# A two-layer decoder step on one core: per-request products of the decode rows in one 32-column strip instead of four, and the prompt's memory keys and values held in a ring slot instead of the arena

## The chip, the core and the metric

The kernel runs on one core of a Trainium2 chip. The time is that of the device, in microseconds (us), from the start of the execution to its end; three runs of the kernel before are given. The profile is that of one execution.

## What is computed

The reference is one inference step of two decoder layers for two groups: a prompt of 256 tokens, and 8 requests that decode one token each. Per layer: a mixer (differential attention beside a Mamba-2 scan), cross-attention to 256 memory tokens, and a feed-forward part (a dense SwiGLU in layer 0, two of eight experts in layer 1). Two places of it matter here, both for the 8 decoding requests, each of which has keys and values of its own:

```python
# differential attention of the decode rows: every request has its own 256 cached values
past_v = cache_attn_v[l, page_table].reshape(bs, past_len, ATT_HEADS, ATT_V_DIM)
...
return jnp.einsum('bhqk,bkhd->bqhd', a.astype(v.dtype), v)
# cross-attention: q (b, L, 4, 256) against mem_k, mem_v (b, 256, 4, 256)
s = jnp.einsum('bqhd,bkhd->bhqk', q, mem_k.astype(q.dtype),
               preferred_element_type=jnp.float32) * (MEM_HEAD_DIM ** -0.5)
p = jax.nn.softmax(s, axis=-1)
o = jnp.einsum('bhqk,bkhd->bqhd', p.astype(x.dtype), mem_v.astype(x.dtype))
```

For the prompt, memory keys and values are computed from `mem_prompt`, are outputs of the step, and are used by the prompt's cross-attention.

## The kernel before

All is float32. SP issues nearly all loads, in a fixed order, into a ring of 6 slots of 2 MB each (`ring`, `RING = 6`). The function `ring_chunks` lists the chunks in that order, each with the number of its DMAs and the event that frees its slot; chunk n may be issued only when chunk n-6 has been freed, and SP waits in order, so that a chunk that waits holds up every later one. In the stretch that matters the list is: K pages, `v`, `z`, `state`, `ckv 0` to `ckv 2`, `V 0` and `V 1` (cached attention values of 4 requests each, freed by the product `oS`), `ckv 3` (freed by `mkv 7`), `out 0`, `out 1`, `cq 0`, `cq 1`, `mK 0` to `mK 3` (memory keys of two requests each, read by VectorE and freed by `qsb`), `mV 0` to `mV 3` (memory values of two requests each, freed by `oV 1`), `co 0`, `co 1`, and then the feed-forward weights.

TensorE's program is one fixed order of named products, each of which takes the next of 8 PSUM banks in turn (`turns.open`) and announces that it is done (`full`); ScalarE ("A") or VectorE ("V") empties the bank. In each layer, around the change, the order is:

1. `attend(0)`: transposes `aT 0 0`, which ScalarE copies out, then the product `O 0`. Then `memory_part(5)`, 8 matmuls of 128 x 512 for the prompt's memory values.
2. `oS`: the decode rows' attention times their cached values, 16 matmuls.
3. `memory_part(6)`; `oSt`, one matmul that gathers the rows of `oS` by request; `attend(1)`: 8 transposes `aT 1 0` and `aT 1 1`, which ScalarE copies out, then `O 1`; `memory_part(7)`; the transposes `mixT` after the RMS norm; the output projection `m`.
4. `mkT` (transposes of the prompt's memory keys), the norm, `cq`, `cS` with VectorE's `memory_scores` between them, `cPT`, `cO` (the prompt's cross-attention output, from its memory values), `sPT`.
5. `oV 0` and `oV 1`: the decode rows' cross-attention output, 32 matmuls into two banks; `soT`, 8 small matmuls that gather and transpose by request; `co`, the projection; the norm; the feed-forward part.

ScalarE, for each `memory_part`, copies the bank to `mem_rows`, stores it by a DMA of its own queue, and before the next such copy waits until that store has landed (`mem_stored`). Its order there is `memory_part(5)`, `memory_part(6)`, the copies of `aT 1 0` and `aT 1 1`.

In `oS` and `oV` the stationary operand is a block of 32 columns of `own_rows` (128 x 32), laid out so that only the 4 columns of request b hold anything, in the place that b has among the 32. The moving operand is 128 x 512. Before the change request b = 4i + j writes the partitions 32j to 32j+32 of the bank, so four neighbouring matmuls address four different strips of 32 columns of the array:

```python
last = mm(bk[32 * j:32 * j + 32, :], own_rows[:, g, 32 * b:32 * b + 32], V4[:, j, g, :],
          i + g == 0, i + g == 2)
```

Each matmul of this kernel in float32 stands as two records in the profile, each with its weight load: the 16 matmuls of `oS` are 32 records, the 32 of `oV` are 64.

The prompt's memory keys and values lie, after they have been stored, in `mem_k` and `mem_v`, 1 MB each, in the arena. SP loads `mem_k` back once all eight stores have landed and `O 1` is done, between `mK 0` and `mK 1`; it loads `mem_v` once `m 7` is done, ahead of `mK 3`.

Of the kernel before, what the change touches and what calls it, by code (L numbers as in the profile page):

```python
# [32 lines left out]
P = 128  # L33
# [49 lines left out]
def constants():  # L83
# [17 lines left out]
    c[:8, C_REQT:C_REQT + 64] = c[:64, C_REQ:C_REQ + 8].T  # L101
    c[:, C_R32:C_R32 + 8] = (i[:, None] % 32 // 4) == np.arange(8)[None, :]
    c[:, C_H32:C_H32 + 4] = (i[:, None] % 4) == np.arange(4)[None, :]
    c[:, C_EPS] = EPS
# [35 lines left out]
class PsumTurns:  # L140
# [29 lines left out]
    def passed(self, eng, name):  # L170

        eng.wait_ge(self.full, self.index[name] + 1)
# [133 lines left out]
def ring_chunks():  # L306
# [3 lines left out]
    for l in range(L):  # L310
# [9 lines left out]
        c += [((l, "cq", i), 1, "pe", (l, "cq", 4 * i + 3)) for i in range(2)]  # L320
        c += [((l, "mK", i), 2, "v", (l, "qsb", 2 * i + 1, 1)) for i in range(4)]
        c += [((l, "mV", i), 2, "pe", (l, "oV", 1)) for i in range(4)]
# [62 lines left out]
def build(nc, a, outs, lots=SLOTS, always=False):  # L385
# [3 lines left out]
    with ExitStack() as ctx:  # L389
# [11 lines left out]
        def sem(name):  # L401
            return ctx.enter_context(nc.semaphore(name))
# [43 lines left out]
        def carve(n, at=None):  # L446
            if at is not None:
                used[0] = at
            o = used[0]
            used[0] += n  # L450
            assert used[0] <= ARENA, used[0]
            return arena[:, o:o + n]
# [46 lines left out]
        sP = carve(256)  # L499
        mem_v = carve(2 * 1024).rearrange("p (t n) -> p t n", t=2)  # L500
        mem_k = carve(2 * 1024, share).rearrange("p (t n) -> p t n", t=2)
        assert used[0] <= share + 8 * 256
        oT = SQ
# [54 lines left out]
        own_heads = own_rows[:].rearrange("p g (b x) -> p g b x", b=8)[:, :, :, 0:4]  # L558
        request_of = const[:, C_R32:C_R32 + 8]
        ident = const[:, C_ID:C_ID + P]  # L560
# [33 lines left out]
        conv_state_landed, stored, state_stored = sem("conv_state_landed"), sem("stored"), sem("state_stored")  # L594
        mem_stored, mem_k_landed, mem_v_landed = sem("mem_stored"), sem("mem_k_landed"), sem("mem_v_landed")
        dve_steps, act_steps, pool_steps = sem("dve_steps"), sem("act_steps"), sem("pool_steps")
# [62 lines left out]
        def _(sp):  # L659
# [36 lines left out]
            for l in range(L):  # L696
# [43 lines left out]
                request_pair("mK", 0)  # L740

                sp.wait_ge(mem_stored, 16 * 8 * (l + 1))
                passed(sp, (l, "O", 1))
                sp.dma_start(mem_k[:], o_mk[l, 0].rearrange("(t p) h d -> p t (h d)", p=P)).then_inc(mem_k_landed, 16)
                for i in range(1, 3):
                    request_pair("mK", i)

                passed(sp, (l, "m", 7))
                copied(sp, (l, "m", 0))
                sp.dma_start(mem_v[:], o_mv[l, 0].rearrange("(t p) h d -> p t (h d)", p=P)).then_inc(mem_v_landed, 16)  # L750
                request_pair("mK", 3)
                for i in range(4):
# [350 lines left out]
        def _(pe):  # L1103
# [12 lines left out]
            def slot(key):  # L1116
                return ring[:, rg.arrived(pe, key), :]
# [93 lines left out]
            for l in range(L):  # L1211
# [198 lines left out]
                copied(pe, (l, "pT"))  # L1410
                for i in range(2):
                    V4 = slot((l, "V", i)).rearrange("p (b g n) -> p b g n", b=4, g=2)
                    for g in range(2):
                        for j in range(4):
                            b = 4 * i + j
                            last = mm(bk[32 * j:32 * j + 32, :], own_rows[:, g, 32 * b:32 * b + 32], V4[:, j, g, :],
                                      i + g == 0, i + g == 2)
                full(last)
# [3 lines left out]
                copied(pe, (l, "oS"))  # L1422
                full(mm(bk[0:8, :], request_of, tmp[:, 0:512], True, True))
                attend(1)
# [5 lines left out]
                columns_of((l, "out", 1), (l, "m"), 4, mixT)  # L1430
                pe.wait_ge(mem_k_landed, 16 * (l + 1))
                for i in range(4):
                    bk = turns.open(pe, (l, "mkT", i))
                    for j in range(2):
                        for t in range(2):
                            last = tr(bk[:, j * 256 + t * P:j * 256 + (t + 1) * P],
                                      mem_k[:, t, (2 * i + j) * P:(2 * i + j + 1) * P], P)
                    full(last)
# [53 lines left out]
                copied(pe, (l, "cPT", 1, 1))  # L1492
                pe.wait_ge(mem_v_landed, 16 * (l + 1))
                for i in range(4):
                    bk = turns.open(pe, (l, "cO", i))
                    for d in range(2):
                        for kt in range(2):
                            last = mm(bk[:, d * 256:(d + 1) * 256],
                                      mem_v[:, kt, i * MD + d * P:i * MD + (d + 1) * P],
                                      cPT[:, kt, i, :], kt == 0, kt == 1)  # L1500
                    full(last)
# [7 lines left out]
                copied(pe, (l, "sPT"))  # L1509
                for n in range(2):  # L1510
                    V2 = [slot((l, "mV", 2 * n + i)).rearrange("p (b t n) -> p b t n", b=2, t=2) for i in range(2)]
                    for t in range(2):
                        for i in range(2):
                            for j in range(4):
                                b = 4 * n + j
                                last = mm(bks[i][32 * j:32 * j + 32, :], own_rows[:, t, 32 * b:32 * b + 32],
                                          V2[j // 2][:, j % 2, t, 512 * i:512 * (i + 1)], n + t == 0, n + t == 2)
                            if n + t == 2:
                                full(last)
# [4 lines left out]
                for m in range(8):  # L1524
                    last = mm(bk[:, m * 8:(m + 1) * 8], ctmp[:, m * P:(m + 1) * P], request_of, True, True)
                full(last)
# [510 lines left out]
        def _(dve):  # L2037
# [86 lines left out]
            for l in range(L):  # L2124
# [211 lines left out]
                def rms(t):  # L2336
# [23 lines left out]
                emptied_after((l, "oS"), V.tensor_tensor(  # L2360
                    tmp[:, 0:512].rearrange("p (h d) -> p h d", h=AH), bk[:].rearrange("p (h d) -> p h d", h=AH),
                    bc(const[:, C_H32:C_H32 + AH], [P, AH, DV], 2), ALU.mult))
                own = mix[0:8, 2, 0:512]
# [94 lines left out]
                for i in range(2):  # L2458
                    bk = take(dve, (l, "oV", i))
                    emptied_after((l, "oV", i), V.tensor_tensor(  # L2460
                        ctmp[:, 512 * i:512 * (i + 1)].rearrange("p (h d) -> p h d", h=2),
                        bk[:].rearrange("p (h d) -> p h d", h=2),
                        bc(const[:, C_H32 + 2 * i:C_H32 + 2 * i + 2], [P, 2, MD], 2), ALU.mult))
                bk = take(dve, (l, "soT"))
# [76 lines left out]
```

## Time and profile before

| | |
|---|---|
| three runs | 1974.16, 1975.9 and 1978.48 us, median 1975.9 us |
| the profiled execution | 1975.9 us, its span (first to last instruction) 1974.1 us |
| TensorE matmul (PE) busy | 1829.2 us, 93% of the span |
| TensorE weight load (PEld) busy | 1383.4 us |
| VectorE (DVE) busy | 1203.6 us |
| ScalarE (ACT) busy | 876.5 us |
| mean granted TensorE clock | 0.958 of full speed |

In the timelines a row is a run of instructions of one kind: its start, the time from the start of the first to the end of the last, the engine, the line, output from inputs, shapes and count; in brackets the idle time of the engine before it and what ended that. A product's real spacing is read from the start of its row to the start of the next. Matmuls are issued through a helper, so all of them have the line L1107 (transposes L1111), and they are told apart by their operands and shapes: `128*32 128x512` is a stationary operand of 128 rows and 32 columns against 512 moving columns.

### The profile page before, as it was taken

To read this page: it belongs to the slowest core of one execution; us is meant where nothing else is said; L and a number is where in the kernel's file an instruction comes from. 1 tells how busy PE (TensorE), PEld (TensorE's weight loads), DVE (VectorE), ACT (ScalarE), POOL (GpSimd) and SP (SyncE) were. 2 spreads that over 40 slices of the span, in tenths; PEclk is the share of its full clock that TensorE was granted. 3 is DMA by queue.
4 is the path that set the end of the run, shared out by engine and by line. 5 is a ranking of instruction groups with operands and counts; after the bars stand their busy time and mean duration, and the time that the engine had idled before them with its cause. 6 is when DMAs were issued, how large, how long until landed. Compare 5 with 4: busy or idle time off the path is not lost.

```text
span 1974.1 us, 24018 instructions
## 1 busy us (share of the span) xinstructions
PE 1829.2 (93%) x8672; PEld 1383.4 (70%) x8672; DVE 1203.6 (61%) x1660; ACT 876.5 (44%) x986; POOL 100.4 (5%) x113
## 2 busy tenths in 40 slices
PE   7989888779999998988887999999999999999995
PEld 3645476569998363547666788888888888888883
DVE  1456534435543185552523788879797979787882
ACT  1121402134443122232113766767676767676762
POOL 0530000000000242000000000000000000000000
PEclk9999989889999999999997999999999999999998
DMA  9455533665435343653472789898999989898940
GB/s 323 135 174 192 201 115 127 243 206 171 160 118 189 113 146 133 214 209 137 167 256 89 252 305 344 310 344 309 344 343 311 368 286 365 294 358 297 354 173 24
DMA packets 298978, 454.05 MB, mean 230 GB/s; under 512 B 10710, under 2 KB 213648, under 8 KB 298886
## 3 DMA queue, kind: packets, MB, share of 16 engines
q1 hardware_dynamic: 294022, 440.47, 65.5%
q0 software_dynamic: 2576, 8.38, 1.3%
q10 hardware_dynamic: 2304, 4.20, 0.6%
q8 instruction: 46, 0.75, 0.2%
q14 instruction: 30, 0.25, 0.0%
HBM read 440.77 MB, written 12.38 MB: 230 GB/s over the span
## 4 chain that ended last, share of the span: by engine, by line
PE 48%; DVE 1%; ACT 1%; issue 0%; DVEq 0%; POOL 0%
PE bank L1107 46%; PE bank L1111 2%; ACT xT L1715 0%; ACT L1710 0%; DVE R L2511 0%; ACT arena L1686 0%; DVE R L2066 0%; ACT SQ L1705 0%; DVE arena L2405 0%; DVE arena L2425 0%; POOL out L834 0%; DVE R L2074 0%; ACT stat L1708 0%; ACT stat L1710 0%; DVEq L2029 0%
## 5 line engine op out<-in xcount | busy, mean ns | idle before, releaser
L1972 DVE TENSOR_TENSOR ring_low<-ring,high 128x2048 fp32r<-128x2048 f32 x264 | 603.7, 2291 | 89.2 <-ACT high L1626 77.9
L1626 ACT ACTIVATE high<-ring 128x2048 fp32r<-128x2048 f32 x264 | 506.2, 1920 | 102.4 <-PE bank L1107 102.3
L1107 PE MATMUL bank<-high,xg_high 128*128 128x512 f32 x704 | 283.5, 403 | 1.8 <-DVE xg_low L1964 1.8
L1107 PE MATMUL bank<-ring_low,xg_high 128*128 128x512 f32 x704 | 275.8, 392 | 0.0
L1107 PE MATMUL bank<-high,xg_low 128*128 128x512 f32 x704 | 275.5, 391 | 0.0
L1107 PE MATMUL bank<-arena 128*128 128x128 f32 (+6 forms) x880 | 177.3, 352 | 15.2 <-ACT arena L1686 12.6
L1107 PE MATMUL bank<-ring,xT 128*128 128x512 f32 (+1 forms) x384 | 180.5, 628 | 6.9 <-ACT xT L1715 3.5
L1107 PEld LDWEIGHTS bank<-arena 128*128 128x128 f32 (+2 forms) x880 | 139.3, 205 | 55.5 <-issue 15.9
L1686 ACT ACTIVATE arena<-bank 128x512 f32<-128x512 f32 (+3 forms) x103 | 51.9, 531 | 283.8 <-PE bank L1107 199.2
L1107 PEld LDWEIGHTS bank<-ring_low,xg_high 128*128 128x128 f32 x704 | 132.6, 188 | 28.2
L1107 PEld LDWEIGHTS bank<-high,xg_high 128*128 128x128 f32 x704 | 132.7, 188 | 27.5 <-issue 2.1
L1107 PEld LDWEIGHTS bank<-high,xg_low 128*128 128x128 f32 x704 | 132.9, 189 | 25.4
L1107 PEld LDWEIGHTS bank<-ring,xT 128*128 128x128 f32 (+1 forms) x384 | 61.9, 165 | 116.6 <-issue 115.1
L1107 PE MATMUL bank<-high,he_high 128*128 128x512 f32 x352 | 138.3, 393 | 0.0
L1107 PE MATMUL bank<-ring_low,he_high 128*128 128x512 f32 x352 | 137.2, 390 | 0.0
L1107 PE MATMUL bank<-high,he_low 128*128 128x512 f32 x352 | 137.1, 389 | 0.0
L2475 DVE TENSOR_TENSOR ring_low<-ring,high 128x2048 fp32r<-128x2048 f32 (+1 forms) x34 | 75.8, 2230 | 96.3 <-ACT high L1693 96.2
L1107 PE MATMUL bank<-xT,ring 128*128 128x264 f32 x512 | 127.0, 407 | 6.9 <-ACT xT L1715 6.9
L1107 PE MATMUL bank<-SQ,ring 128*128 128x264 f32 x512 | 119.7, 398 | 1.6 <-DVE SQ L2386 0.9
L1107 PEld LDWEIGHTS bank<-xT,ring 128*128 128x128 f32 x512 | 99.8, 199 | 30.2 <-issue 12.1
L1107 PEld LDWEIGHTS bank<-SQ,ring 128*128 128x128 f32 x512 | 100.3, 197 | 19.7 <-DVE SQ L2386 1.1
L1107 PE MATMUL bank<-ring,memT 128*128 128x512 f32 x256 | 113.8, 597 | 0.0
(296 smaller groups left out, 2408.8 us busy)
## 6 DMA issues: line engine op xcount, KB each, us to landing
ring<-in_w_exp_gu SPq DMA_DIRECT2D x176, 1024.0 KB, 8.1
ring<-in_w_exp_down SPq DMA_DIRECT2D x40, 2048.0 KB, 8.7
ring<-in_w_in SPq DMA_DIRECT2D x12, 2048.0 KB, 11.1
ring<-in_w_ffn_gu SPq DMA_DIRECT2D x22, 1024.0 KB, 8.3
ring<-in_w_ckv SPq DMA_DIRECT2D x8, 2048.0 KB, 8.8
ring<-in_cache_mem_k SPq DMA_DIRECT2D x16, 1024.0 KB, 8.2
ring<-in_cache_mem_v SPq DMA_DIRECT2D x16, 1024.0 KB, 6.5
ring<-in_cache_attn_k SPq DMA_DIRECT2D x32, 256.0 KB, 4.5
```

Source lines behind the costliest of these rows:

```text
L1107: return M.matmul(out, lhsT, rhs, start=start, stop=stop)
L1111: return M.transpose(out, in_, ident[0:n, 0:n])
L1626: S.activation(high_bufs[h % HIGH_BUFS][:], ring[:, s, j * HALF:(j + 1) * HALF], ACT.Copy).then_inc(split_high, 1)
L1686: emptied_after(name, S.activation(dst, src(bk), func))
L1972: V.tensor_tensor(ring_low[:, s, part], ring[:, s, part], high_bufs[h % HIGH_BUFS][:], ALU.subtract).then_inc(split_low, 1)
L2475: V.tensor_tensor(ring_low[:, s, part], ring[:, s, part], high, ALU.subtract).then_inc(ffn_low, 1)
```

## The change

`oS` and `oV` write one strip: all eight requests accumulate into the partitions 0 to 32 of the bank, one matmul after the other, and what reads the result (VectorE's masked multiplies, `oSt`, `soT`) takes 32 rows instead of 128. The number of matmuls and their shapes stay. The prompt's memory keys and values are loaded into a ring slot of their own, the new chunk `mkv`, both halves at once, behind `mK 0`; the slot is freed by `cO 3`. The chunks behind it move by one place in the ring. `mem_k`, `mem_v` and their two semaphores go.

```diff
-        c += [((l, "mK", i), 2, "v", (l, "qsb", 2 * i + 1, 1)) for i in range(4)]
+        mem = [((l, "mK", i), 2, "v", (l, "qsb", 2 * i + 1, 1)) for i in range(4)]
+        c += mem[:1] + [((l, "mkv"), 2, "pe", (l, "cO", 3))] + mem[1:]
...
+                s = rg.claim(sp, (l, "mkv"))
                 sp.wait_ge(mem_stored, 16 * 8 * (l + 1))
-                passed(sp, (l, "O", 1))
-                sp.dma_start(mem_k[:], o_mk[l, 0].rearrange("(t p) h d -> p t (h d)", p=P)).then_inc(mem_k_landed, 16)
-                for i in range(1, 3):
+                for i, src in enumerate((o_mk, o_mv)):
+                    sp.dma_start(ring[:, s, :].rearrange("p (t n) -> p t n", t=2)[:, :, 1024 * i:1024 * (i + 1)],
+                                 src[l, 0].rearrange("(t p) h d -> p t (h d)", p=P)).then_inc(landed[s], 16)
+                for i in range(1, 4):
                     request_pair("mK", i)
-
-                passed(sp, (l, "m", 7))
-                copied(sp, (l, "m", 0))
-                sp.dma_start(mem_v[:], o_mv[l, 0].rearrange("(t p) h d -> p t (h d)", p=P)).then_inc(mem_v_landed, 16)
-                request_pair("mK", 3)
...
-                for i in range(2):
-                    V4 = slot((l, "V", i)).rearrange("p (b g n) -> p b g n", b=4, g=2)
+                for b in range(8):
+                    V4 = slot((l, "V", b // 4)).rearrange("p (b g n) -> p b g n", b=4, g=2)
                     for g in range(2):
-                        for j in range(4):
-                            b = 4 * i + j
-                            last = mm(bk[32 * j:32 * j + 32, :], own_rows[:, g, 32 * b:32 * b + 32], V4[:, j, g, :],
-                                      i + g == 0, i + g == 2)
+                        last = mm(bk[0:32, :], own_rows[:, g, 32 * b:32 * b + 32], V4[:, b % 4, g, :],
+                                  b + g == 0, b + g == 8)
...
-                full(mm(bk[0:8, :], request_of, tmp[:, 0:512], True, True))
+                full(mm(bk[0:8, :], request_of, tmp[0:32, 0:512], True, True))
...
-                for n in range(2):
-                    V2 = [slot((l, "mV", 2 * n + i)).rearrange("p (b t n) -> p b t n", b=2, t=2) for i in range(2)]
+                for b in range(8):
+                    V2 = slot((l, "mV", b // 2)).rearrange("p (b t n) -> p b t n", b=2, t=2)
                     for t in range(2):
                         for i in range(2):
-                            for j in range(4):
-                                b = 4 * n + j
-                                last = mm(bks[i][32 * j:32 * j + 32, :], own_rows[:, t, 32 * b:32 * b + 32],
-                                          V2[j // 2][:, j % 2, t, 512 * i:512 * (i + 1)], n + t == 0, n + t == 2)
-                            if n + t == 2:
+                            last = mm(bks[i][0:32, :], own_rows[:, t, 32 * b:32 * b + 32],
+                                      V2[:, b % 2, t, 512 * i:512 * (i + 1)], b + t == 0, b + t == 8)
+                            if b + t == 8:
                                 full(last)
...
-                    last = mm(bk[:, m * 8:(m + 1) * 8], ctmp[:, m * P:(m + 1) * P], request_of, True, True)
+                    last = mm(bk[:, m * 8:(m + 1) * 8], ctmp[0:32, m * P:(m + 1) * P], request_of, True, True)
```

The waits for `mem_k_landed` (ahead of `mkT`) and `mem_v_landed` (ahead of `cO`) become the wait for the slot `mkv`, ahead of `mkT`. The two masks in the constants, and VectorE's multiplies at L2360 (`oS`) and L2460 (`oV`), go from 128 rows to 32, with as many elements in each row.

## Rows read from the trace of the kernel before

**Rows 1.** The page: busy time of TensorE, and the chain that ended last.
```profile
PE 1829.2 (93%) x8672; PEld 1383.4 (70%) x8672; DVE 1203.6 (61%) x1660; ACT 876.5 (44%) x986; POOL 100.4 (5%) x113
...
PE 48%; DVE 1%; ACT 1%; issue 0%; DVEq 0%; POOL 0%
```

**Rows 2.** Timeline of TensorE's matmuls in layer 0, from attend(0) to mixT.
```profile
220.20 1.13 PE L1107 MATMUL bank<-arena 128*128 128x128 f32 x8 [1.42 <-ACT arena L1686]
221.17 7.03 PE L1107 MATMUL bank<-ring,memT 128*128 128x512 f32 x16
228.13 3.64 PE L1107 MATMUL bank<-ring,own_rows 128*32 128x512 f32 x32
231.70 7.13 PE L1107 MATMUL bank<-ring,memT 128*128 128x512 f32 x16
238.76 1.02 PE L1107 MATMUL bank<-arena,const 128*8 128x512 f32 x2
239.72 1.09 PE L1111 MATMUL bank<-const,arena 128*128 128x128 f32 x8
244.58 3.39 PE L1107 MATMUL bank<-arena 128*128 128x128 f32 x16 [3.77 <-ACT arena L1686]
247.76 7.35 PE L1107 MATMUL bank<-ring,memT 128*128 128x512 f32 x16
...
260.61 1.76 PE L1111 MATMUL bank<-const,arena 128*128 128x128 f32 x7 [4.62 <-DVE arena L2349]
```

**Rows 3.** Timeline of TensorE's matmuls in layer 0, oV and soT.
```profile
379.44 7.07 PE L1107 MATMUL bank<-ring,own_rows 128*32 128x512 f32 x64 [0.47 <-issue]
387.41 1.92 PE L1107 MATMUL bank<-const,arena 128*128 128x8 f32 x16 [0.90 <-DVE arena L2460]
```

**Rows 4.** Timeline of all engines in layer 0: z of the 8 decode rows.
```profile
158.29 7.03 PE L1107 MATMUL bank<-ring,xT 128*8 128x512 f32 x16
...
165.25 0.73 PE L1107 MATMUL bank<-pair_in,pick 40*128 40x512 f32 x2
```

**Rows 5.** Timeline of VectorE in layer 0: the two reads of oV.
```profile
385.71 0.69 DVE L2460 TENSOR_TENSOR arena<-bank,const 128x512 f32<-128x512 f32 x1 [6.49 <-PE bank L1107]
386.57 0.69 DVE L2460 TENSOR_TENSOR arena<-bank,const 128x512 f32<-128x512 f32 x1 [0.17 <-PE bank L1107]
```

**Rows 6.** Timeline of TensorE's matmuls in layer 1: oS, O 1 and oV.
```profile
853.03 3.64 PE L1107 MATMUL bank<-ring,own_rows 128*32 128x512 f32 x32
...
869.40 3.55 PE L1107 MATMUL bank<-arena 128*128 128x128 f32 x16 [3.68 <-ACT arena L1686]
...
1004.22 7.07 PE L1107 MATMUL bank<-ring,own_rows 128*32 128x512 f32 x64 [0.57 <-issue]
```

**Rows 7.** Timeline of ScalarE in layer 0: memory_part(5)'s store, memory_part(6)'s copy, aT's copies.
```profile
235.35 0.34 ACTq L1788 DMA_DIRECT2D out<-mem_rows  x1
242.34 0.60 ACT L1686 ACTIVATE mem_rows<-bank 128x512 f32<-128x512 f32 x1 [7.02 <-DMA out<-mem_rows]
...
243.35 1.08 ACT L1686 ACTIVATE arena<-bank 128x512 f32<-128x512 f32 x2 [0.42 <-ACT mem_rows L1686]
```

**Rows 8.** Stretch of O 1: busy time of each engine, granted clock, DMA share, GB/s.
```profile
244.50:248.00 3.50, 3.42 (x17) 3.45 (x18) 0.49 (x1) 2.94 (x4) 0.00 (x0) 0.57 0.77 304
```

**Rows 9.** The tile own_rows: duration in ns, least, median and most.
```profile
L1107 PEld LDWEIGHTS bank<-ring,own_rows x192: 106/110/110, 228.1 to 1010.3; 128*32 128x32 f32 x192
L1107 PE MATMUL bank<-ring,own_rows x192: 589/592/617, 228.1 to 1010.7; 128*32 128x512 f32 x192
```

**Rows 10.** Timeline of SP's queue: mV 0 to 3, co 0 and 1.
```profile
322.36 33.73 SPq L736 DMA_DIRECT2D ring<-in_cache_mem_v  x8
360.24 4.18 SPq L683 DMA_DIRECT2D ring<-in_w_co  x2
```

**Rows 11.** DMA issues from 322 to 400 us: KB each, us to landing.
```profile
ring<-in_cache_mem_v SPq DMA_DIRECT2D x8, 1024.0 KB, 6.3
```

**Rows 12.** Timeline of VectorE in layer 0: first of memory_scores for requests 6 and 7.
```profile
341.80 0.42 DVE L2425 SCALAR_TENSOR_TENSOR arena<-ring,bank 128x256 f32<-128x256 f32 x1 [1.48 <-PE bank L1107]
```

More of the change, by code:

```diff
@@ L101, in constants @@
     c[:8, C_REQT:C_REQT + 64] = c[:64, C_REQ:C_REQ + 8].T
-    c[:, C_R32:C_R32 + 8] = (i[:, None] % 32 // 4) == np.arange(8)[None, :]
-    c[:, C_H32:C_H32 + 4] = (i[:, None] % 4) == np.arange(4)[None, :]
+    c[:32, C_R32:C_R32 + 8] = (r[:32, None] // 4) == np.arange(8)[None, :]
+    c[:32, C_H32:C_H32 + 4] = (r[:32, None] % 4) == np.arange(4)[None, :]
     c[:, C_EPS] = EPS
@@ L499, in build @@
         sP = carve(256)
-        mem_v = carve(2 * 1024).rearrange("p (t n) -> p t n", t=2)
-        mem_k = carve(2 * 1024, share).rearrange("p (t n) -> p t n", t=2)
-        assert used[0] <= share + 8 * 256
         oT = SQ
@@ L558, in build @@
         own_heads = own_rows[:].rearrange("p g (b x) -> p g b x", b=8)[:, :, :, 0:4]
-        request_of = const[:, C_R32:C_R32 + 8]
+        request_of = const[0:32, C_R32:C_R32 + 8]
         ident = const[:, C_ID:C_ID + P]
@@ L594, in build @@
         conv_state_landed, stored, state_stored = sem("conv_state_landed"), sem("stored"), sem("state_stored")
-        mem_stored, mem_k_landed, mem_v_landed = sem("mem_stored"), sem("mem_k_landed"), sem("mem_v_landed")
+        mem_stored = sem("mem_stored")
         dve_steps, act_steps, pool_steps = sem("dve_steps"), sem("act_steps"), sem("pool_steps")
@@ L1430, in _ @@
                 columns_of((l, "out", 1), (l, "m"), 4, mixT)
-                pe.wait_ge(mem_k_landed, 16 * (l + 1))
+                mkv = slot((l, "mkv")).rearrange("p (t n) -> p t n", t=2)
                 for i in range(4):
@@ L1436, in _ @@
                             last = tr(bk[:, j * 256 + t * P:j * 256 + (t + 1) * P],
-                                      mem_k[:, t, (2 * i + j) * P:(2 * i + j + 1) * P], P)
+                                      mkv[:, t, (2 * i + j) * P:(2 * i + j + 1) * P], P)
                     full(last)
@@ L1492, in _ @@
                 copied(pe, (l, "cPT", 1, 1))
-                pe.wait_ge(mem_v_landed, 16 * (l + 1))
                 for i in range(4):
@@ L1498, in _ @@
                             last = mm(bk[:, d * 256:(d + 1) * 256],
-                                      mem_v[:, kt, i * MD + d * P:i * MD + (d + 1) * P],
+                                      mkv[:, kt, 1024 + i * MD + d * P:1024 + i * MD + (d + 1) * P],
                                       cPT[:, kt, i, :], kt == 0, kt == 1)
@@ L2360, in _ @@
                 emptied_after((l, "oS"), V.tensor_tensor(
-                    tmp[:, 0:512].rearrange("p (h d) -> p h d", h=AH), bk[:].rearrange("p (h d) -> p h d", h=AH),
-                    bc(const[:, C_H32:C_H32 + AH], [P, AH, DV], 2), ALU.mult))
+                    tmp[0:32, 0:512].rearrange("p (h d) -> p h d", h=AH), bk[0:32, :].rearrange("p (h d) -> p h d", h=AH),
+                    bc(const[0:32, C_H32:C_H32 + AH], [32, AH, DV], 2), ALU.mult))
                 own = mix[0:8, 2, 0:512]
@@ L2460, in _ @@
                     emptied_after((l, "oV", i), V.tensor_tensor(
-                        ctmp[:, 512 * i:512 * (i + 1)].rearrange("p (h d) -> p h d", h=2),
-                        bk[:].rearrange("p (h d) -> p h d", h=2),
-                        bc(const[:, C_H32 + 2 * i:C_H32 + 2 * i + 2], [P, 2, MD], 2), ALU.mult))
+                        ctmp[0:32, 512 * i:512 * (i + 1)].rearrange("p (h d) -> p h d", h=2),
+                        bk[0:32, :].rearrange("p (h d) -> p h d", h=2),
+                        bc(const[0:32, C_H32 + 2 * i:C_H32 + 2 * i + 2], [32, 2, MD], 2), ALU.mult))
                 bk = take(dve, (l, "soT"))
```

## The prediction

> **What bounds the kernel.** I read the page first. TensorE is busy 93% of the span, and the chain that ended last is made of TensorE's work [rows 1]. So time put onto TensorE's own order is time of the kernel, unless it stands just ahead of a place where TensorE waits for something that doesn't wait for TensorE. Next I read TensorE's timeline through the two places that the change touches: `oS` with what follows it [rows 2], `oV` with `soT` [rows 3]. The reader is to see in it how long each product holds TensorE, and which gaps lie behind it. Then the timelines of ScalarE and VectorE [rows 5, 7, 12], for who ends those gaps. Last, SP's queue and the time a load takes [rows 10, 11], because the new ring chunk can make loads late.
>
> **The packing.** This is the large term. Before, 16 matmuls of `oS` take from 228.13 to 231.70, 3.57 us [rows 2]: 32 records, one for every 0.11 us. Yet one such record lasts 0.59 us [rows 9]. So several run at once. What does one matmul of this size take with no neighbour in another strip? The nearest row is `z` of the 8 decode rows [rows 4]: 128 rows, 8 stationary columns, 512 moving ones, 8 matmuls (16 records) that all address the same columns and accumulate in one bank. The row lasts 7.03 us, and its last record 0.59 as each does, so a record comes every (7.03 - 0.59)/15 = 0.429 us, a matmul every 0.86. A full 128 columns cost as much: `memory_part(5)`, also 8 matmuls, has a row of 7.03 too [rows 2]. So the number of stationary columns doesn't matter, and 32 lies between 8 and 128: both bounds give 0.86. Packed, a matmul of `oS` costs 3.57/16 = 0.223, a fourth of it (3.9 times less).
>
> After the change all address the strip at partition 0, as `z` does, and nothing can lie beside anything. The row of `oS`, 32 records, then lasts 31 x 0.429 + 0.59 = 13.9 us against 3.64: +10.3. That of `oV`, 64 records, lasts 63 x 0.429 + 0.59 = 27.6 against 7.07 [rows 3]: +20.5. Sum 30.8 us for a layer. Layer 1 has the same rows, 3.64 and 7.07 [rows 6].
>
> The Trainium skill ("TensorE: Matmul & The Clock Gate", Part 3) states the same mechanism, an output at partitions 32j lands in its own column group and the groups run together, but gives 2.38 times for three such tiles. Scaled to four tiles, my estimate from that page, packing would be worth some 3.2 times, and unpacking would cost about 28 us a layer; the trace's own 3.9 decides.
>
> **What hides `oV`'s part: nothing.** VectorE's two reads of `oV` begin at 385.71 and 386.57, each ended by TensorE [rows 5], and `soT` begins right behind them at 387.41 after a wait of 0.90 for VectorE [rows 3]. The chain is strict: `sPT`, `own_rows`, `oV`, masked multiply, `soT`, copy, `co`. In the new order the last two matmuls are one of `oV 0` and one of `oV 1`, 0.86 apart, as the two reads are now, so the tail doesn't change. +20.5 stands.
>
> **What hides `oS`'s part: a little.** Behind `oS` lie `memory_part(6)`, `oSt` and 8 transposes, and then TensorE waits 3.77 us for ScalarE's copies of `aT` [rows 2]. ScalarE wasn't late because of TensorE: it stood 7.02 us until the store of `memory_part(5)`, issued at 235.35, had landed at 242.34, copied `memory_part(6)`, and only then `aT`, at 243.35 [rows 7]. `memory_part(5)` lies ahead of `oS`, so that store keeps its time. With TensorE 10.3 us later, `memory_part(6)` ends at 249.1 (238.76 + 10.3), long after 242.34; ScalarE copies it at once and has `aT` next. What stays of the gap is a copy's latency; the nearest row is the gap ahead of `O 0`, 1.42 us with a `mem_rows` copy just ahead of it as here [rows 2]. Saved: 3.77 - 1.42 = 2.35. The bounds: nothing, and all 3.77.
>
> A second saving hangs on it. `O 1` after the gap of 3.77 takes from 244.58 to 247.76, 3.18 us for 16 records, at a granted clock of 0.57 [rows 2, 8], near the lower level of 1.2 GHz. `O 0`, after a gap of 1.42, takes 0.97 for 8 records of the same shape (220.20 to 221.17), so 1.94 for 16. If the gap is short, the clock doesn't fall: 1.2 saved. Bounds 0 and 1.4, the latter with `memory_part(7)`, 7.35 against 7.03. I take 1.2. Layer 1 shows the same gap, 3.68, and `O 1` of 3.55 [rows 6].
>
> What is late next: `memory_part(7)`, ScalarE, VectorE's norm, the gap of 4.62 ahead of `mixT` [rows 2]. The norm waits on ScalarE behind `memory_part(7)`, which moves with TensorE, so this gap stays. The store of `memory_part(6)`, some 7 us from 250, lands before `memory_part(7)` ends at about 261.
>
> So `oS` costs 10.3 - 2.35 - 1.2 = 6.8 us a layer.
>
> **The readers.** VectorE's multiplies keep 512 elements a row, 0.69 us [rows 5], only with fewer partitions. `oSt` and `soT` contract over 32 rows instead of 128; they cost 1.02 and 1.92 us [rows 2, 3], set by columns and count, which stay. Zero, with bounds of some tenths either way.
>
> **The ring.** Bytes don't change: 2 MB come back either way. No gap of TensorE in the rows is ended by a load, so an earlier `mem_v` gains nothing. Can a load be late? The chunks behind `mkv` now wait for the event one place further on. `V 0`, `V 1` are freed by the longer `oS`; `cq 1` and `mK 0`, which take their slots, are 10 us later and wanted only behind the output projection and the norm. `mK 3` waits for `cq 3`, as `mV 0` does now, at 322.36 [rows 10]; a load lands in 6.3 us (median) [rows 11], and VectorE first wants it at 341.80 [rows 12]: 13 us spare. `mV 0` waits for `cq 7` and `mV 1` for `qsb 1`, the events of `mV 1` and `mV 2` before, which were all out by 356.1 (322.36 + 33.73) [rows 10]. The tight one is `mV 2`, which waits for `cO 3`, with `mV 3`, `co 0` and `co 1` behind it on SP. `cO 3` is done before `oV` starts at 379.44, so `mV 2` has landed by about 385.7. `oV` reaches request 4 after 16 matmuls, 13.7 us, at 393.2: 7 us spare. `mV 3` is wanted 6.9 us later, at 400, `co 0` at some 410 (387.41 + 1.92 + 20.5, behind `soT` [rows 3]), `co 1` half of `co` later; at 6.3 us a chunk they have landed by 392, 398 and 405. Covered, by `oV`'s own length: if `oV` took 7 us as now, all of these would be late. The feed-forward loads wait for `oV 1` in both kernels, with all of `co` in between.
>
> **The sum.** A layer: 20.5 + 6.8 = 27.3 us; two: 54.6. The profiled execution took 1975.9 (span 1974.1), which is also the median of the three runs, so the forecast is 1975.9 + 54.6, about 2030. With the bounds of the savings, 0 to 5.2 a layer, the likeliest case spans 1975.9 + 2 x 25.6 to 1975.9 + 2 x 30.8, that is 2027 to 2037.5.
>
> **The rivals.**
>
> *Weight loads come into the open.* Each of 96 records a layer has a load of 0.110 us [rows 9]. Were it not hidden behind the matmul before it, +10.6 a layer: 2030 + 21 = 2051. Against it: in `z`, also one strip, the records stand 0.429 apart, as do those with 128 columns to load; the loads are hidden. For it: `z` loads only 8 columns. Chance 0.06. The Trainium skill states in the same Part ("TensorE: Matmul & The Clock Gate", Part 3) that a weight load overlaps running matmuls only if its row group differs; here it never does, in `z` neither, so by that rule `z` should be slower than it is, and the trace doesn't agree.
>
> *The clock falls in a narrow stretch.* 27.6 us with a quarter of the array at work is longer than any here. If it fell to 1.2 GHz after the first 7 us of `oV` (as long as `z` holds), the other 20.6 would double: +41 in all, 2071. Against it: `z` uses 8 columns and keeps 0.429 a record to its end. Chance 0.05.
>
> *Loads late behind `cO 3`.* Speaks for it: four chunks are held by one event. If each took twice 6.3 us, `mV 2` would come at 392, in time, `mV 3` at 405 where it is wanted at 400, `co 0` at 417 where it would then be wanted at 415: +7 us a layer. As 6.3 is a median and not the least, I price it at +5 a layer: 2040. Chance 0.07.
>
> *Not slower: the packed matmuls don't really overlap.* The ends of records are modelled; if four starts stood together while the array worked them off in turn, the packing would be worth nothing, and the time would stay 1976. It decides if `oS` after the change still took under 4 us. Against it: VectorE reads `oV 0` at 385.71, 6.3 us after the first start [rows 3, 5], ended by TensorE; worked off in turn, 31 matmuls would need 27. Chance 0.01. That the waits behind `oV` swallow 20.5 us can't be, since each is ended by work that waits for `oV`; another 0.01 for a gain through SP's queue that I don't see.
>
> **Chances and range.** The likeliest 0.80, the rivals 0.06, 0.05, 0.07, 0.02. The range reaches down a few us for phases of the clock that I can't place (a gap's clock fall can come or stay out, 1 to 2 us each) and up to the late loads: 2022 to 2041; outside lie the open weight loads, the clock and the last two, 0.13, and what I can't see. A change under 0.2% is about what can't be told from none. Slower by more 0.98, within 0.01, faster 0.01.
>
> **What the profile after would show.** `own_rows` records 0.43 apart, rows of about 13.9 (`oS`) and 27.6 us (`oV`) in each layer; the gap ahead of `O 1` down to some 1.4 us and its clock at full; the gap of 4.6 ahead of `mixT` unchanged; no gap inside `oV` or ahead of `co` ended by a DMA; `soT` and `oSt` as before. Wrong would make it: records 0.54 apart (weight loads), a granted clock near 0.5 inside `oV`, or a gap at `oV`'s request 4.

## The result, and the profile after

The changed kernel takes 2027.9 us (median of 4 runs, 2026.47 to 2030.48) against 1976.9 for the kernel before (4 runs, 1974.16 to 1978.48). The ratio is 1.0261, 95% interval 1.0243 to 1.0279: slower by 48 to 55 us. The forecast was 2030, slower. The profiled execution has a span of 2030.7 us, 56.6 more than the profile before. It took 2032.4 us as a whole, more than each of the four timed ones, so its rows add up to some us more than the medians do.

The page first: busy time, and the chain that ended last. The helper's line is now L1102 (transposes L1106).

```profile
PE 1892.6 (93%) x8672; PEld 1397.6 (69%) x8672; DVE 1203.4 (59%) x1660; ACT 875.8 (43%) x986; POOL 100.2 (5%) x113
...
PE 48%; DVE 1%; ACT 1%; issue 0%; DVEq 0%; POOL 0%
```

Against [rows 1], TensorE has as many instructions and is busy 63.4 us longer; no other engine does more. TensorE's timeline in layer 0, the rows that answer to [rows 2]:

```profile
221.35 7.03 PE L1102 MATMUL bank<-ring,memT 128*128 128x512 f32 x16
228.31 13.92 PE L1102 MATMUL bank<-ring,own_rows 128*32 128x512 f32 x32
242.16 7.13 PE L1102 MATMUL bank<-ring,memT 128*128 128x512 f32 x16
249.23 1.02 PE L1102 MATMUL bank<-arena,const 32*8 32x512 f32 x2
250.18 1.10 PE L1106 MATMUL bank<-const,arena 128*128 128x128 f32 x8
252.11 2.02 PE L1102 MATMUL bank<-arena 128*128 128x128 f32 x16 [0.83 <-ACT arena L1676]
253.97 7.03 PE L1102 MATMUL bank<-ring,memT 128*128 128x512 f32 x16
...
266.49 2.91 PE L1106 MATMUL bank<-const,arena 128*128 128x128 f32 x16 [4.62 <-DVE arena L2339]
```

`oS` went from 3.64 to 13.92 us. The gap ahead of `O 1` went from 3.77 to 0.83, and `O 1` from 3.39 to 2.02; the gap ahead of `mixT` is the same 4.62. So from the start of `oS` to that of `mixT` the kernel lost 38.18 - 32.48 = 5.7 us, not 10.3. Where the gap went stands on ScalarE, the rows that answer to [rows 7]:

```profile
235.53 0.34 ACTq L1778 DMA_DIRECT2D out<-mem_rows  x1
249.40 0.60 ACT L1676 ACTIVATE mem_rows<-bank 128x512 f32<-128x512 f32 x1 [13.90 <-PE bank L1102]
250.02 0.34 ACTq L1778 DMA_DIRECT2D out<-mem_rows  x1
250.88 1.08 ACT L1676 ACTIVATE arena<-bank 128x512 f32<-128x512 f32 x2 [0.88 <-PE bank L1106]
```

The copy of `memory_part(6)` was released by the store (7.02) before; now it waits for TensorE (13.90), because the store has long landed. Then `oV` and `soT`, with the start of `co` behind them, and the same two places of layer 1 [rows 3, 6]:

```profile
386.01 27.63 PE L1102 MATMUL bank<-ring,own_rows 128*32 128x512 f32 x64 [0.52 <-DVE own_rows L2446]
414.50 1.92 PE L1102 MATMUL bank<-const,arena 32*128 32x8 f32 x16 [0.86 <-DVE arena L2450]
416.78 28.72 PE L1102 MATMUL bank<-SQ,ring 128*128 128x264 f32 x128 [0.36 <-issue]
...
880.16 13.92 PE L1102 MATMUL bank<-ring,own_rows 128*32 128x512 f32 x32
...
1037.91 27.63 PE L1102 MATMUL bank<-ring,own_rows 128*32 128x512 f32 x64 [0.52 <-DVE own_rows L2446]
```

The start of `co` in the kernel before:

```profile
389.69 28.72 PE L1107 MATMUL bank<-SQ,ring 128*128 128x264 f32 x128 [0.36 <-issue]
```

No gap stands inside `oV`, and behind it stand only waits of 0.86 and 0.36, which were 0.90 and 0.36 before: no load was waited for. The stretches of `oV`, with TensorE's granted clock and the DMA share in the last columns:

```profile
386.00:400.00 14.00, 13.99 (x33) 3.63 (x34) 0.00 (x0) 0.00 (x0) 0.00 (x0) 1.00 1.03 404
400.00:414.00 14.00, 13.63 (x32) 3.30 (x30) 1.01 (x2) 0.00 (x0) 0.00 (x0) 1.00 0.47 173
```

The clock is 1.00 throughout (2.4 GHz). The DMA engines are full in the first half: here the four chunks come in that `cO 3` held back, and the share of 0.47 in the second half puts their end at about 407, 9 us ahead of `co`. The tile `own_rows`, least, median and most in ns, answers to [rows 9]: no duration has moved, each load and each matmul is what it was, but four no longer run at a time.

```profile
L1102 PEld LDWEIGHTS bank<-ring,own_rows x192: 106/110/110, 228.3 to 1064.5; 128*32 128x32 f32 x192
L1102 PE MATMUL bank<-ring,own_rows x192: 589/592/617, 228.3 to 1064.9; 128*32 128x512 f32 x192
```

### The profile page after: what moved, and what is told of

It is laid out like the page before. It is cut to its first block, busy times and chain, and to the rows that moved or that the text cites. A ratio compares the mean times of both kernels' runs of the same rounds, so it can differ in the third digit from the quotient of the medians.

```text
span 2030.7 us, 24038 instructions
## 1 busy us (share of the span) xinstructions
PE 1892.6 (93%) x8672; PEld 1397.6 (69%) x8672; DVE 1203.4 (59%) x1660; ACT 875.8 (43%) x986; POOL 100.2 (5%) x113
## 4 chain that ended last, share of the span: by engine, by line
PE 48%; DVE 1%; ACT 1%; issue 0%; DVEq 0%; POOL 0%
PE bank L1102 46%; PE bank L1106 2%; ACT L1700 0%; DVE R L2501 0%; ACT xT L1705 0%; DVE R L2056 0%; ACT SQ L1695 0%; ACT arena L1676 0%; DVE arena L2395 0%; DVE arena L2415 0%; POOL out L829 0%; DVE R L2064 0%; ACT stat L1698 0%; ACT stat L1700 0%; DVEq L2019 0%
## 5 line engine op out<-in xcount | busy, mean ns | idle before, releaser
L1102 PE MATMUL bank<-high,xg_high 128*128 128x512 f32 x704 | 283.7, 403 | 1.8 <-DVE xg_low L1954 1.8
L1102 PE MATMUL bank<-ring_low,xg_high 128*128 128x512 f32 x704 | 275.9, 392 | 0.0
L1102 PE MATMUL bank<-high,xg_low 128*128 128x512 f32 x704 | 275.4, 391 | 0.0
L1102 PE MATMUL bank<-ring,xT 128*128 128x512 f32 (+1 forms) x384 | 180.7, 629 | 6.3 <-ACT xT L1705 3.5
L1102 PE MATMUL bank<-arena 128*128 128x128 f32 (+6 forms) x816 | 157.7, 341 | 8.8 <-ACT arena L1676 6.3
L1102 PEld LDWEIGHTS bank<-arena 128*128 128x128 f32 (+2 forms) x816 | 122.4, 198 | 45.4 <-issue 15.4
L1102 PEld LDWEIGHTS bank<-ring_low,xg_high 128*128 128x128 f32 x704 | 132.6, 188 | 28.4
L1102 PEld LDWEIGHTS bank<-high,xg_high 128*128 128x128 f32 x704 | 132.7, 189 | 27.5 <-issue 2.1
L1102 PEld LDWEIGHTS bank<-high,xg_low 128*128 128x128 f32 x704 | 132.9, 189 | 25.5
L1102 PEld LDWEIGHTS bank<-ring,xT 128*128 128x128 f32 (+1 forms) x384 | 62.1, 166 | 116.1 <-issue 114.5
L1102 PE MATMUL bank<-high,he_high 128*128 128x512 f32 x352 | 138.4, 393 | 0.0
L1102 PE MATMUL bank<-ring_low,he_high 128*128 128x512 f32 x352 | 137.2, 390 | 0.0
L1102 PE MATMUL bank<-high,he_low 128*128 128x512 f32 x352 | 137.1, 389 | 0.0
L1102 PE MATMUL bank<-xT,ring 128*128 128x264 f32 x512 | 127.0, 407 | 6.9 <-ACT xT L1705 6.9
L1102 PE MATMUL bank<-SQ,ring 128*128 128x264 f32 x512 | 120.6, 400 | 1.6 <-DVE SQ L2376 0.9
L1102 PEld LDWEIGHTS bank<-xT,ring 128*128 128x128 f32 x512 | 99.9, 199 | 30.2 <-issue 12.1
L1102 PEld LDWEIGHTS bank<-SQ,ring 128*128 128x128 f32 x512 | 100.8, 198 | 20.1 <-DVE SQ L2376 1.1
L1102 PE MATMUL bank<-ring,memT 128*128 128x512 f32 x256 | 113.3, 595 | 0.0
```

What stands on the lines that cost most here:

```text
L1102: return M.matmul(out, lhsT, rhs, start=start, stop=stop)
```

## The experiments

Times are medians. Kernels 1 to 4 were run beside the kernel before at 1976.1, kernels 5 to 8 beside it at 1975.3; 9 to 11 are one profiled execution each, taken for their rows. Their times aren't compared: the kernel before, run once beside them, took 1980.4.

**1. The ring part alone.** `ring_chunks`, SP's loads and the reads of `mkv` as after; the products in four strips as before.

```diff
+        c += mem[:1] + [((l, "mkv"), 2, "pe", (l, "cO", 3))] + mem[1:]
...
+                s = rg.claim(sp, (l, "mkv"))
...
                         for j in range(4):
                             b = 4 * i + j
                             last = mm(bk[32 * j:32 * j + 32, :], ...
```

> Four strips as before, but the ring chunk for the prompt's memory keys and values as after. Theory (the loads behind cO 3 are covered only by the longer oV): in the profile after, the four chunks behind cO 3 come in at 390 to 420 GB/s, about 5.5 us each, from 383 us on. With oV of 7 us, requests 4 to 7 need mV 2 and mV 3, some 11.5 us after cO 3, while TensorE is there 6 us after it: a gap of about 5 us inside oV ended by a load, in each layer, +10 us in all, near 1987. Rival (the ring change costs nothing by itself): no gap, 1977.

Measured: 1999.6, ratio 1.0113 (1.0098 to 1.0128), +23.4 us, more than twice what I expected. TensorE's timeline at `oV` in layer 0:

```profile
378.64 3.64 PE L1102 MATMUL bank<-ring,own_rows 128*32 128x512 f32 x32 [0.47 <-issue]
389.04 6.28 PE L1102 MATMUL bank<-ring,own_rows 128*32 128x512 f32 x32 [6.76 <-DMA ring<-in_cache_mem_v]
396.22 2.10 PE L1102 MATMUL bank<-const,arena 128*128 128x8 f32 x16 [0.90 <-DVE arena L2454]
398.68 31.66 PE L1102 MATMUL bank<-SQ,ring 128*128 128x264 f32 x128 [0.36 <-issue]
```

And windows of the gap, of the second half of `oV`, and of the start of `co`:

```profile
382.20:389.00 6.80, 0.08 (x4) 0.00 (x0) 0.00 (x0) 0.00 (x0) 0.00 (x0) 0.90 1.02 411
389.00:395.30 6.30, 6.26 (x32) 1.57 (x32) 0.69 (x1) 0.00 (x0) 0.00 (x0) 0.57 1.05 388
...
400.00:404.00 4.00, 4.00 (x10) 3.06 (x10) 0.00 (x0) 0.00 (x0) 0.00 (x0) 0.50 1.10 349
```

The place and the mechanism are the theory's: halfway through `oV` TensorE waits 6.76 us for `mV 2` and `mV 3`, while the DMA engines run at 411 GB/s. What I left out is what the gap does to the clock: the second half of `oV` takes 6.28 instead of 3.64 at a clock of 0.57, and `co` 31.66 instead of 28.72, with 0.50 at its start. 6.76 + 2.64 + 2.94 = 12.3 us. Layer 1 shows the same:

```profile
1027.44 6.22 PE L1102 MATMUL bank<-ring,own_rows 128*32 128x512 f32 x32 [6.86 <-DMA ring<-in_cache_mem_v]
...
1037.07 31.61 PE L1102 MATMUL bank<-SQ,ring 128*128 128x264 f32 x128 [0.36 <-issue]
```

Twice 12.3 is 24.7, about the measured 23.4. Only `mV 2` and `mV 3` were late: `co` starts after a wait of 0.36 that no load ended. The ring change isn't free by itself.

**2. The strip part alone.** Products and their readers as after, `mem_k` and `mem_v` in the arena as before.

```diff
+                        last = mm(bk[0:32, :], own_rows[:, g, 32 * b:32 * b + 32], V4[:, b % 4, g, :],
+                                  b + g == 0, b + g == 8)
```

> One strip as after, but mem_k and mem_v in the arena as before. Theory: the whole cost is the serial matmuls, less what the gap ahead of O 1 gives back; the ring part is hidden, so this takes what the full change takes, 2028 to 2031. Rival (the ring's own cost is in the full change too): 2018, ten less.

Measured: 2031.2, ratio 1.0273 (1.0260 to 1.0286). That is the full change (1.0243 to 1.0279) and not ten less, so the strips carry the whole loss. With experiment 1: the ring part costs 23 us beside an `oV` of 7 us and nothing beside one of 27.6. The two parts don't add up; the loss of the one covers that of the other.

**3. Only `oS` in one strip.**

> Only oS in one strip, oV in four, arena as before. Theory: +10.3 us on TensorE, of which the gap ahead of O 1 gives back 2.9 (3.77 to 0.83) and its clock 1.3, so about +6 us a layer, +12 in all, 1988 to 1989. Rival (nothing is given back, the profile's gaps only move): +20.6, 1997.

```diff
+                        last = mm(bk[0:32, :], own_rows[:, g, 32 * b:32 * b + 32], V4[:, b % 4, g, :],
...
                                 last = mm(bks[i][32 * j:32 * j + 32, :], own_rows[:, t, 32 * b:32 * b + 32],
```

Measured: 1991.8, ratio 1.0079 (1.0067 to 1.0092), +15.7: between the two, 3 us above the theory's figure and 5 below the rival's. The profiled execution was the fastest of six, at 1987.2; its stretches stand in the table under experiment 7 (+5.8 and +6.5 from `oS` to `oV`, as the theory has it, and 2.3 behind the start of the experts). Where the slower executions, up to 1994.8, lose the rest isn't shown. The profile shows the gap at 0.83 behind a product of 13.92, as after:

```profile
224.74 13.92 PE L1107 MATMUL bank<-ring,own_rows 128*32 128x512 f32 x32
...
248.53 2.02 PE L1107 MATMUL bank<-arena 128*128 128x128 f32 x16 [0.83 <-ACT arena L1684]
```

**4. Two strips.** Request b = 2i + j writes the partitions 32j to 32j+32 with j 0 or 1, in both products.

```diff
+                        for j in range(2):
+                            b = 2 * i + j
+                            last = mm(bk[32 * j:32 * j + 32, :], own_rows[:, g, 32 * b:32 * b + 32], V4[:, b % 4, g, :],
```

> oS and oV in two strips, arena as before. Theory: matmuls in different strips run together, as many as there are strips, so oS takes 7.0 us (+3.4) and oV 13.9 (+6.8). The +3.4 of oS puts memory_part(6) where ScalarE's store has just landed, so the gap ahead of O 1 gives back 2.9 and the clock 1.3: oS costs nothing or slightly less than nothing. A layer +6, in all +12 to +14, 1989 to 1991. Rivals: no giving back, +20.4, 1997; or two strips run no better than one, +51, 2028.

Measured: 1990.4, ratio 1.0066 (1.0054 to 1.0078), +14.3, at the upper end of what was expected.

```profile
228.74 7.06 PE L1107 MATMUL bank<-ring,own_rows 128*32 128x512 f32 x32
...
245.67 2.02 PE L1107 MATMUL bank<-arena 128*128 128x128 f32 x16 [0.83 <-ACT arena L1686]
...
379.52 13.93 PE L1107 MATMUL bank<-ring,own_rows 128*32 128x512 f32 x64 [0.52 <-DVE own_rows L2456]
```

`oS` in one, two and four strips takes 13.92, 7.06 and 3.64 us; `oV` 27.63, 13.93 and 7.07. As many run together as there are strips.

**5. The kernel before with a second row buffer**, so that `memory_part(6)` needn't wait for the store of `memory_part(5)`.

```diff
+                    rows = qkr[:, 1, 0:512] if i == 6 else mem_rows[:]
-                    if n >= 1:
+                    if n >= 1 and i != 6:
                         act.wait_ge(mem_stored, 16 * n)
-                    copy_out((l, "mkv", i), mem_rows[:], lambda bk: bk[:])
+                    copy_out((l, "mkv", i), rows, lambda bk: bk[:])
...
+                    act.dma_start(out[:, 512 * (c % 2):512 * (c % 2 + 1)], rows
```

> The kernel before, with a second row buffer for memory_part(6), so that ScalarE needn't wait for the store of memory_part(5). Theory (the gap of 3.77 ahead of O 1 is that store and nothing else): the gap falls to 0.83, as after the change, and O 1 runs at full clock, 4.2 us a layer, -8.4 in all, near 1968. Rival (the gap has another cause, that the longer oS happened to cover): the gap stays, 1976.

Measured: 1971.7, ratio 0.9983 (0.9973 to 0.9993), -3.6: faster, by less than half of what was expected. The gap is where the theory wants it:

```profile
226.00 3.64 PE L1107 MATMUL bank<-ring,own_rows 128*32 128x512 f32 x32
...
239.52 2.02 PE L1107 MATMUL bank<-arena 128*128 128x128 f32 x16 [0.83 <-ACT arena L1686]
```

**6. The same buffer in the kernel after**, by the same edit.

> The kernel after with the same second row buffer. Theory: the longer oS already covers the store, the gap is 0.83 with or without the buffer, so nothing changes against after: 2027 to 2032. The distance to the second buffer in the kernel before is then the full 61.6 us of serial matmuls. Rival (the buffer helps anyhow): 2020.

Measured: 2030.3, ratio 1.0275 (1.0257 to 1.0294): no change against after, whose gap was already 0.83 and stays so.

```profile
250.51 2.02 PE L1102 MATMUL bank<-arena 128*128 128x128 f32 x16 [0.83 <-ACT arena L1676]
```

So the gap was that store, and the longer `oS` covers it. With the buffer in both, where no gap is left to hide anything, the strips cost 58.6 us by the medians and 61.2 by the spans of the two profiles, for an expected 61.6.

**7. Only `oS` in two strips**: 3.4 us more of TensorE's time in each layer, ahead of a gap of 3.8.

```diff
-                            last = mm(bk[32 * j:32 * j + 32, :], own_rows[:, g, 32 * b:32 * b + 32], V4[:, j, g, :],
-                                      i + g == 0, i + g == 2)
+                            last = mm(bk[32 * j:32 * j + 32, :], own_rows[:, g, 32 * b:32 * b + 32], V4[:, b % 4, g, :],
+                                      i + g == 0, i + g == 4)
```

Here i runs over 4, j over 2 and b = 2i + j; `oV` is untouched.

> Only oS in two strips, oV in four, all else as before: 3.4 us more of TensorE's time in each layer. Theory: the gap ahead of O 1 gives back 2.9 and its clock 1.3, so the longer product costs nothing, -0.8 us a layer, 1974 to 1977. Rival (time on the engine that bounds is paid): +6.8, 1983.

Measured: 1979.8, ratio 1.0019 (1.0008 to 1.0030), +4.5. By the time alone neither theory is right. The stretches between the starts of products say where (worked out from the timelines of TensorE, start of row to start of row, us):

```
                        oS to oV  oV to co  co to oS  oS to oV  oV to co  co to experts     experts
                         layer 0   layer 0    0 to 1   layer 1   layer 1        layer 1  to the end
before                     151.3      10.2     463.3     151.2      10.2           76.7       882.9
before, again (9)          151.0      10.3     463.2     151.1      10.2           76.7       883.1
after                      157.7      30.8     463.4     157.8      30.8           76.8       885.3
1 ring alone               150.9      20.0     467.1     151.2      20.1           78.0       884.6
2 strips alone             157.6      30.8     463.3     157.8      30.8           76.7       885.3
3 oS in one strip          157.1      10.2     463.3     157.7      10.3           76.8       885.2
4 two strips               150.8      17.1     463.4     150.9      17.1           76.8       885.3
5 second rows              147.2      10.3     463.4     147.5      10.8           77.6       885.1
5 again (11)               147.2      10.2     463.4     147.5      10.8           80.8       884.3
6 second rows, after       157.6      30.8     463.3     157.8      30.8           76.8       885.4
7 oS two strips            150.7      10.2     463.3     150.9      10.8           80.7       884.4
7 again (10)               150.8      10.2     463.4     150.9      10.8           77.6       885.1
8 both gaps                143.9      10.8     466.5     144.0      10.7           80.8       884.5
```

From `oS` to `oV`, the only stretch that kernel 7 touches, it is 0.6 and 0.3 us shorter than before, though its `oS` is 3.4 us longer: there the time was given back. It lost 6 us in layer 1 after that, in work that it doesn't touch.

**8. Both gaps.** The second row buffer, and ScalarE's part of the last RMS norm ahead of its copy of `memory_part(7)`.

```diff
                 rms(1)
+                rms(2)
                 memory_part(7)
-                rms(2)
```

> The kernel before with the second row buffer, and ScalarE's share of the last RMS norm moved ahead of its copy of memory_part(7). Theory: the gap ahead of O 1 falls to 0.83, that ahead of mixT from 4.62 to about 1.5, and with neither gap the clock stays up, so O 1 gives 1.3 us and mixT with the projection behind it 2 to 3 us. In all some 10 us a layer, 1956, faster than both kernels. Rival (the gap ahead of mixT is VectorE's own norm and not the order on ScalarE): as with the second buffer alone, 1968.

Measured: 1968.2, ratio 0.9958 (0.9943 to 0.9973): faster than both kernels, by 7 us and not by 19. TensorE's timeline in layer 0 (`mixT`, the projection `m`, and `co`), the clock at the start of `m`, and the row of `m` in the kernel before:

```profile
251.85 1.68 PE L1111 MATMUL bank<-const,arena 128*128 128x128 f32 x16 [1.64 <-DVE arena L2350]
254.62 31.70 PE L1107 MATMUL bank<-SQ,ring 128*128 128x264 f32 x128 [1.08 <-DVE SQ L2387]
...
381.63 31.33 PE L1107 MATMUL bank<-SQ,ring 128*128 128x264 f32 x128 [0.36 <-issue]
```

```profile
254.60:262.00 7.40, 7.38 (x20) 5.85 (x21) 0.43 (x1) 0.00 (x0) 0.00 (x0) 0.59 0.99 396
```

```profile
263.97 31.16 PE L1107 MATMUL bank<-SQ,ring 128*128 128x264 f32 x128 [0.44 <-DVE SQ L2386]
```

The gaps of 4.62 and 0.44 became 1.64 and 1.08, so most of the 4.62 was the order on ScalarE. But the projection takes 31.70, more than the 31.16 before, against the 28.72 that `co`, of the same shape, takes at full clock: the clock was low all the same, at 0.59, though the gaps were short. From `oS` to `oV` 7.3 us were gained a layer instead of 10. Some 7 us were lost again from the start of `co` on, 3.1 in layer 0 and 4.1 in layer 1, 2.6 of each because `co` is now slow in both layers (31.33 and 31.37).

**9, 10, 11. Second profiles** of the kernel before, of 7 and of 5.

> The kernel before, profiled a second time, to see how far stretches that no edit touches differ between two executions. Theory A (the falls of the clock land by chance): the expert part, 882.9 us in the first profile and 884.4 to 885.4 in all others, comes out near 885 here, and the stretch from co to the experts in layer 1 may be 77 or 81. Theory B (each kernel has its own places): 882.9 and 76.7 again.

> The kernel with only oS in two strips, profiled a second time. Its first profile had lost 4.0 us between the start of co and the experts in layer 1 (80.7 against 76.7), with a granted clock of 0.83 in co. Theory A (chance): 76.7 to 77.6 here. Theory B (this kernel's own timing makes the clock fall there): 80.7 again, which would explain why its median is 4 us above before though the stretch from oS to oV is 0.5 us shorter.

> The kernel before with the second row buffer, profiled a second time; the first gained 4.1 and 3.7 us from oS to oV and lost 0.9 between co and the experts in layer 1 and 2.2 in the experts. Theory A (chance): the gain from oS to oV stays at 4 a layer, and the losses lie elsewhere or are absent. Theory B: the same places, the same sizes.

Measured: 1974.8, 1979.3 and 1972.9. Neither theory holds whole. The kernel before has 76.7 and 883.1 again, so its short last stretch is no luck of one execution. `co` in layer 1 is slow in both profiles of kernel 7, and in both of kernel 5 too, at 31.3 (first the row of kernel 7's second profile and its clock, then the clock in the second profile of the kernel before):

```profile
1014.77 31.32 PE L1107 MATMUL bank<-SQ,ring 128*128 128x264 f32 x128 [0.36 <-issue]
```

```profile
1014.00:1030.00 16.00, 15.64 (x59) 12.96 (x60) 2.38 (x6) 0.00 (x0) 0.00 (x0) 0.81 1.09 351
```

```profile
1014.00:1030.00 16.00, 16.00 (x74) 13.66 (x73) 3.01 (x7) 0.00 (x0) 0.00 (x0) 1.00 1.10 350
```

But the 80.7 of kernel 7 became 77.6, and the 77.6 of kernel 5 became 80.8: of these losses some 3 us come and go from one execution to the next. They lie in two short products ahead of the experts, the transposes of `xT` and the router's. The latter in kernel 7, first and second profile:

```profile
1062.57 7.32 PE L1107 MATMUL bank<-wr,xT 128*128 128x8 f32 x48
```

```profile
1062.04 5.15 PE L1107 MATMUL bank<-wr,xT 128*128 128x8 f32 x48
```

What makes the clock fall in `co` there, behind an `oV` with the same waits at its ends, stays open.

## Why the prediction was right, and where it missed

*The packing.* Forecast: rows of 13.9 and 27.6 us, 0.429 a record. Measured: 13.92 and 27.63, in both layers. The nearest row, `z` with 8 columns at 7.03 for 16 records, priced it to a tenth of a us. Experiment 4 shows the mechanism: half the strips, twice the time. A rival would be that two matmuls can't add into one bank at a time. But in the new `oS` all of them add into one bank, and in the new `oV` neighbours take turns between two, and both come at 0.43 us a record: (13.92 - 0.59)/31 and (27.63 - 0.59)/63. The strip of the array and the 32 partitions that it writes can't be told apart by these runs. The Trainium skill ("TensorE: Matmul & The Clock Gate", Part 3) gives 2.38 times for three tiles; here two strips give 1.97 and four 3.82 (13.92/7.06, 13.92/3.64). The estimate from that page, 28 us a layer, would have been 2.8 us a layer too low.

*`oV` fully exposed.* From `oV` to `co` 10.2 became 30.8 us in both layers, +20.6 against the forecast +20.5. The waits at both ends stayed (0.86, 0.36).

*`oS` partly hidden.* The mechanism was right, and experiments 5 and 6 show it: without the wait for the store the gap is 0.83 with a short `oS` and a long one. Its size was a little off: the gap fell to 0.83, not 1.42, since at `O 0`, where I took the 1.42 from, one copy trails a `mem_rows` copy closely, and here a whole `oSt` lies between. The saving is 2.9 for the gap and 1.3 for `O 1` (3.18 from start to start before, 1.86 after), with 0.3 more for `memory_part(7)`, instead of 2.35 + 1.2. Up to `mixT` layer 0 lost 5.7 us; from `oS` to `oV`, where some 0.7 more went in the work behind, the layers lost 6.4 and 6.6 us against the forecast 6.8. So two small misses, a saving 1 us too small and a loss of 0.7 not foreseen, partly cancelled.

*The readers.* `oSt` 1.02 and `soT` 1.92, as before.

*The ring.* Hidden, as forecast, and by the cover that the prediction named. The case without it is experiment 1: of the loads of which the prediction says that "all of these would be late", `mV 2` and `mV 3` were, `co 0` and `co 1` were not. The prediction gave that case no price. It is 12 us a layer, and nearly half of it (5.6) is clock, which my expectation for that run had left out too.

*The rivals.* Weight loads in the open: no, 0.429 a record with loads of 0.110. The rule that the prediction took from the Trainium skill ("TensorE: Matmul & The Clock Gate", Part 3), that a load overlaps only if the row group differs, the trace doesn't bear out for these products. The same Part also lets a load go ahead when it targets the background weight buffer, which the prediction left out; with that the trace agrees, though no run here tests it. The clock: 1.00 all through `oV`. Late loads: none. Not slower: `oS` didn't stay under 4 us.

*The sum.* Up to the start of the experts in layer 1 the profiles are 54.2 us apart (1145.44 against 1091.21), for a forecast of 54.6; the stretch from there to the end adds 2.4 us that I hadn't, in work that no edit touches. Most of it isn't in the experts but in the first product of the last norm, before (L1107, clock 0.73) and after (L1102, clock 0.56):

```profile
1945.36 5.23 PE L1107 MATMUL bank<-R,mean_col 128*128 128x264 f32 x16 [8.94 <-DVE R L2511]
```

```profile
2000.08 6.80 PE L1102 MATMUL bank<-R,mean_col 128*128 128x264 f32 x16 [9.15 <-DVE R L2501]
```

The kernel before is short there in both of its profiles (882.9 and 883.1), all others take 884.3 to 885.4; why is open. The medians are 51.0 apart, 3.6 less than the sum, and no profile shows where the timed executions save that. The kernels with the long products measured 1.0261, 1.0273 and 1.0275, 51 to 55 us, so the 2030 stands within what such a measurement can tell.

## What to carry to other kernels

A product with 32 output columns costs what 128 columns cost, unless its neighbours in program order address other strips of the array: two strips were worth 1.97 times, four 3.82. Price an operation that the trace doesn't show by its nearest row, and a wait behind it by what the waiting engine is itself held by: a gap held by a store shrinks when TensorE comes later. And test the parts of a change alone: a part that costs nothing inside the change may cost 1% without it.

## What the runs showed of the hardware that was not expected

A gap of 6.8 us of TensorE cost 12.3, because the work behind it ran at about half clock for some us (0.57, then 0.50). Shortening gaps gave less than their length: with 2.9 and then another 2.3 us a layer of gaps taken away, the clock was still low in `m` (31.70, with gaps of only 1.64 and 1.08 ahead, against 31.16 before), and now it was low in `co` too (28.72 before; 31.31 in layer 1 of kernel 5, 31.33 and 31.37 in the two layers of kernel 8). So the 7.8 us that the second row buffer gained between `oS` and `oV` came out as 3.6 in the median. Some of these places repeat from profile to profile of the same kernel; others, worth 3 us, don't.
